# Fourier products of all heads gathered around the first head of a DeltaNet mixer

### Which function is being tuned?

```python
def gdn_chunked(q, k, v, beta, g, h0):
    ...
    a_mat = eye + jnp.where(pos[:, None] > pos[None, :], beta[..., :, None] * decay * kk, 0.0)
    gamma = jnp.exp(G)
    rhs = jnp.concatenate([beta[..., None] * v, (beta * gamma)[..., None] * k], axis=-1)
    sol = lax.linalg.triangular_solve(a_mat, rhs, left_side=True, lower=True, unit_diagonal=True)
    v_t, w = sol[..., :dv], sol[..., dv:]
    p_qk = jnp.einsum('bhnck,bhnmk->bhncm', q, k) * decay
    ...
    def step(h, xc):
        qg_c, pqk_c, vt_c, w_c, kd_c, gl_c = xc
        u = vt_c - jnp.einsum('bhck,bhkv->bhcv', w_c, h)
        o = jnp.einsum('bhck,bhkv->bhcv', qg_c, h) + jnp.einsum('bhcm,bhmv->bhcv', pqk_c, u)
        h = h * gl_c[..., None, None] + jnp.einsum('bhck,bhcv->bhkv', kd_c, u)
        return h, o
    ...

def mixer_output(o, z, f, g_onorm, w_out):
    ...
    gd = (rmsnorm(o, g_onorm) * jax.nn.silu(zz)).reshape(b, l, GDN_W).astype(z.dtype)
    ff = f.reshape(b, l, FOURIER_GROUPS, FOURIER_GC).astype(jnp.float32)
    fr = jnp.fft.fft2(ff, axes=(1, 3), norm='ortho').real.reshape(b, l, FOURIER_W).astype(z.dtype)
    return jnp.concatenate([gd, fr], axis=-1) @ w_out
```

### What does the change do?

All heads' Fourier work is done in stages -1 and 0, in the scan's banks S0 and S1, which no scan uses yet. The positions' products are made for 129 of the 256 positions, cosine and sine parts apart; the other positions are formed from the difference of the two on VectorE. The q products and the two VectorE operations that use them go behind the last level (but for the last head). The output's normalization goes behind the first level's masked copy, its gate behind the second level, its low part behind the third. The rows of gains are written out through a transpose, two rows at a time; their coefficients are worked out earlier.

```diff
 def fnet_channels(m):            # TensorE
-    m.wait("vb_ok", 8)
+    if m.h == 0:
+        pe.wait_ge(c2_in, 16)
+    m.last("f_mid_ok")
     for t in range(2):
-        last = mm(ps[:, B_A, 256 * t:256 * t + 256], qzf[:, 2 * HEADS + m.h, P * t:P * t + P], dft_c)
+        last = mm(ps[:, B_S0, 256 * t:256 * t + 256], qzf[:, 2 * HEADS + m.h, P * t:P * t + P], dft_c)
 def fnet_positions(m):
     m.wait("f_mid_ok")
-    m.wait("p_half")
-    for n, (f, t) in enumerate(((0, 0), (0, 1), (1, 0), (1, 1))):
-        last = mm(ps[:, B_B, 0:SEQ], f_mid[:, t, P * f:P * f + P], dft_t[:, f, t, :], n == 0, n == 3)
+    m.last("f_v")
+    for f in range(2):
+        for t in range(2):
+            last = mm(ps[:, B_S1, SEQ * f:SEQ * f + P + 1], f_mid[:, t, P * f:P * f + P],
+                      dft_t[:, f, t, 0:P + 1], t == 0, t == 1)
...
 # TensorE, order of the stages (the lines of the scan, b, stay where they are)
 if not m:
     if a:
+        fnet_channels(fn[0])
         transposed(a, None)
+        fnet_positions(fn[0])
+        fnet_channels(fn[1])
...
 y_level(m, 0)
+if first: fnet_positions(fn[1])
 token_k(m, 0, a)
+if first: fnet_channels(fn[2])
 x_level(m, 0)
 token_k(m, 1, a)
+if first: fnet_positions(fn[2])
 y_level(m, 1)
+if first: fnet_channels(fn[3])
 query_decays(m)
 x_level(m, 1)
+if first: fnet_positions(fn[3])
...
 y_level(m, 2)
+if first: fnet_channels(fn[4])
 x_level(m, 2)
+if first: fnet_positions(fn[4])
...
 y_level(m, 3)
+if first: fnet_channels(fn[5])
 x_level(m, 3)
-token_v(m, 1)
+if first: fnet_positions(fn[5])
+if i == HEADS - 1:
+    token_v(m, 1)
 if b: scan_read(b, 6)
-products_q(m)
+if first: fnet_channels(fn[6])
+if i == HEADS - 1:
+    products_q(m)
+else:
+    token_v(m, 1)
 if b: scan_write(b, 6)
 y_level(m, 4)
 if b: scan_read(b, 7)
-fnet_channels(m)
+if first:
+    fnet_positions(fn[6])
+    fnet_channels(fn[7])
 x_level(m, 4)
 if b: scan_write(b, 7)
-fnet_positions(m)
+if first: fnet_positions(fn[7])
+if i < HEADS - 1: products_q(m)
 solve_w(m)
...
 # ScalarE
 def fnet_mid(m):
-    nc.scalar.activation(flat(f_mid[:]), ps[:, B_A, :], ACT.Copy).then_inc(hs["f_mid_ok"], 1)
+    nc.scalar.activation(flat(f_mid[:]), ps[:, B_S0, :], ACT.Copy).then_inc(hs["f_mid_ok"], 1)
+def fnet_even(m):
+    m.wait("f_b")
+    m.last("f_v")
+    nc.scalar.activation(sq_o[:, 0:P + 1], ps[:, B_S1, 0:P + 1], ACT.Copy).then_inc(hs["f_even"], 1)
...
 # VectorE
 def fnet_out(m):
-    m.wait("f_b")
-    m.last("f_hi")
-    nc.vector.tensor_copy(f_out[:], ps[:, B_B, 0:SEQ]).then_inc(hs["f_v"], 1)
+    m.wait("f_even")
+    m.last("f_lo")
+    nc.vector.tensor_tensor(f_out[:, 0:P + 1], sq_o[:, 0:P + 1], ps[:, B_S1, SEQ:SEQ + P + 1],
+                            ALU.add).then_inc(hs["f_v"], 1)
+    nc.vector.tensor_tensor(f_out[:, P + 1:SEQ], sq_o[:, P - 1:0:-1],
+                            ps[:, B_S1, SEQ + P - 1:SEQ:-1], ALU.subtract).then_inc(hs["f_v"], 1)
...
 # VectorE, order (in stage 0 the heads' fnet_out and fnet_lo stand between the levels)
-if was:
-    output(was)
-    output_lo(was)
 level_Y(m, 0)
 if b: scan_u(b, 1)
+if was: output_root(was)
 token_k(m, 0, 0)
...
+if was: output_gate(was)
 level_Y(m, 2)
...
+if was: output_lo(was)
 level_Y(m, 3)
...
 level_T(m, 3)
-query_half(m)
+if i == HEADS - 1: query_half(m)
 if b: scan_state(b, 6)
-query_matrix(m)
+if i == HEADS - 1: query_matrix(m)
 level_Y(m, 4)
...
 level_S(m, 4)
-fnet_out(m)
-fnet_lo(m)
+if i < HEADS - 1:
+    query_half(m)
+    query_matrix(m)
...
 # GpSimd
-def gain_out(n, s, coefs_done):
-    pool.wait_ge(coef_ok, coefs_done)
-    pool.dma_start(gain_rows[n].rearrange("(k p) -> p k", p=P), post_g[:, s, :],
-                   allow_slow_non_contiguous=True).then_inc(row_out, 16)
+def gain_out(pair):
+    pool.wait_ge(row_ok, pair + 1)
+    pool.dma_start(gain_rows[2 * pair:2 * pair + 2].rearrange("n (k p) -> (n k) p", p=P), row_sb[:])\
+        .then_inc(row_out, 16)
```

More of the change, by code:

```diff
@@ L223, in build_layer @@
         cs = sb("cs", [P, KT, 2], R_LATE + 2048)
+        row_sb = sb("row_sb", [32, P], R_LATE + 2304)
         pick = sb("pick", [P, 2, 32], R_LATE + 3072)
@@ L392, in build_layer @@
         row_out, gr_ok = sem("row_out"), sem("gr_ok")
+        post_ok, row_T, row_ok = sem("post_ok"), sem("row_T"), sem("row_ok")
         coef_ok, y_scaled, ln_ok, acc3_zero = sem("coef_ok"), sem("y_scaled"), sem("ln_ok"), sem("acc3_zero")
@@ L413, in build_layer @@
             "kT": 2, "kd_ok": 2, "kbg_ok": 2, "vT": 2, "vb_ok": 8, "gam_mm": 1, "gam_exp": 1, "qg_ok": 1, "dT_mm": 1,
-            "dT_exp": 1, "qk_mm": 1, "p_half": 1, "p_ok": 3, "f_a": 1, "f_mid_ok": 1, "f_b": 1, "f_v": 1, "f_hi": 1,
+            "dT_exp": 1, "qk_mm": 1, "p_half": 1, "p_ok": 3, "f_a": 1, "f_mid_ok": 1, "f_b": 1, "f_even": 1, "f_v": 2, "f_hi": 1,
             "f_lo": 1,
@@ L557, in _ @@
             pool.sem_inc(mod_ok, 1)
-            def gain_out(n, s, coefs_done):
-                pool.wait_ge(coef_ok, coefs_done)
-                pool.dma_start(gain_rows[n].rearrange("(k p) -> p k", p=P), post_g[:, s, :],
-                               allow_slow_non_contiguous=True).then_inc(row_out, 16)
+            def gain_out(pair):
+                pool.wait_ge(row_ok, pair + 1)
+                pool.dma_start(gain_rows[2 * pair:2 * pair + 2].rearrange("n (k p) -> (n k) p", p=P), row_sb[:])\
+                    .then_inc(row_out, 16)
             def gain_in(n, dst):
-                pool.wait_ge(row_out, 16 * max(2, n + 1))
+                pool.wait_ge(row_out, 16 * (n // 2 + 1))
                 pool.dma_start(dst, gain_rows[n:n + 1, :].to_broadcast([P, D])).then_inc(gr_ok, 16)
-            gain_out(0, 0, 4)
-            gain_out(1, 1, 4)
+            gain_out(0)
             pool.wait_ge(units_done, PART_SLOTS + 2 * S_KV.weight - 8)
@@ L577, in _ @@
                 pool.dma_start(x_again[:, t, :], src).then_inc(x_re, 16)
+            gain_out(1)
             pool.wait_ge(mod_ok, 16)
@@ L596, in _ @@
                 strict_beta(Head(pool, h))
-            gain_out(2, 1, 6)
             pool.wait_ge(hs["qk_mm"], HEADS)
@@ L601, in _ @@
             nc.gpsimd.memset(acc3[:], 0.0).then_inc(acc3_zero, 1)
-            gain_out(3, 1, 7)
             gain_in(3, gr[:, 0, :])
@@ L696, in mixer_act, with fnet_between @@
             act.wait_ge(norm_ok, 2 * HEADS)
+            fn = [Head(act, h) for h in range(HEADS)]
+            def fnet_between(h):
+                fnet_even(fn[h])
+                if h + 1 < HEADS:
+                    fnet_mid(fn[h + 1])
+                fnet_hi(fn[h])
             for i in range(-1, HEADS + 1):
                 a, m, b = heads_of(act, i)
+                first = i == 0
+                if first:
+                    fnet_mid(fn[1])
+                    fnet_even(fn[0])
+                    fnet_hi(fn[0])
                 was = Head(act, i - 2) if i >= 2 else None
@@ L703, in mixer_act @@
                     out_root(was)
+                if not m and a:
+                    fnet_mid(fn[0])
+                if first:
+                    fnet_between(1)
+                    fnet_between(2)
+                if m:
+                    query_decays(m)
+                if first:
+                    fnet_even(fn[3])
+                    fnet_hi(fn[3])
+                if a:
+                    transposed(a)
+                if first:
+                    fnet_mid(fn[4])
+                if was:
                     out_hi(was)
                 if m:
[L706 to L709, removed]
+                    if first:
+                        fnet_even(fn[4])
+                        fnet_hi(fn[4])
                     values(m, 0)
                     gamma_rows(m)
+                    if first:
+                        fnet_mid(fn[5])
+                        fnet_even(fn[5])
+                        fnet_hi(fn[5])
                     values(m, 1)
-                    fnet_mid(m)
+                    if first:
+                        fnet_mid(fn[6])
+                        fnet_between(6)
                 if i == HEADS - 1:
@@ L729, in mixer_act @@
                 if m:
-                    fnet_hi(m)
+                    if first:
+                        fnet_even(fn[7])
+                        fnet_hi(fn[7])
                     w_out_of(m)
@@ L752, in split_hi, with post_row @@
                                      ACT.Copy).then_inc(hi_ready, 1)
+            def post_row(pair):
+                act.wait_ge(row_T, pair + 1)
+                if pair:
+                    act.wait_ge(row_out, 16 * pair)
+                nc.scalar.activation(row_sb[:], ps[0:32, 7, 0:P], ACT.Copy).then_inc(row_ok, 1)
             def square(n, src, column):
@@ L792, in ffn_round @@
                             nc.scalar.preload_act_table_set("natural_log_exp_and_others")
+                    if sums is not None and sums[0] == 0 and u == 5:
+                        post_row(0)
                     if row is not None and u == 20:
@@ L974, in _ @@
```

(132 more changed lines are left out.)

1 line of the change is left out of this document (removed).

### What did one profiled run look like?

The page is one execution under the profiler, slowest core; times in us unless marked ns, Lnnn a source line. Parts: engine busy times, 40 slices in busy tenths (PEclk is TensorE's granted clock), DMA queues, the critical chain, the costliest instruction groups (busy, mean ns, idle before and its releaser), DMA issues. The chain is left out here.

```text
span 3137.9 us, 44120 instructions
## 1 busy us (share of the span) xinstructions
PE 3018.2 (96%) x18262; PEld 2492.7 (79%) x18262; DVE 1801.8 (57%) x1977; ACT 965.7 (31%) x1211; POOL 22.6 (1%) x27
## 2 busy tenths in 40 slices
PE   5899999999999999998979999999998999999998
PEld 3588888888888888887868898777777888888887
DVE  3337565675555656555665464666655665565666
ACT  3222222222212122221343345222234433343433
POOL 0000000000000000000000000000000000000000
PEclk9999999999999999999989999999999999999999
DMA  8835444454544657567723353000154555555554
GB/s 316 294 104 189 146 162 148 152 196 136 171 151 148 247 189 274 198 217 177 287 63 94 108 164 105 2 2 2 64 171 143 183 192 187 187 183 191 182 193 135
DMA packets 305077, 506.05 MB, mean 161 GB/s; under 512 B 8253, under 2 KB 227909, under 8 KB 289061
## 3 DMA queue, kind: packets, MB, share of 16 engines
q1 hardware_dynamic: 302624, 494.73, 47.3%
q0 software_dynamic: 1472, 8.85, 0.8%
q10 hardware_dynamic: 836, 0.33, 0.0%
HBM read 501.75 MB, written 2.13 MB: 161 GB/s over the span
## 5 line engine op out<-in xcount | busy, mean ns | idle before, releaser
L1959 PE MATMUL ps<-xn,parts 128*128 128x512 f32 (+1 forms) x9008 | 1796.2, 361 | 16.4 <-DVE parts L1311 13.8
L1959 PEld LDWEIGHTS ps<-xn,parts 128*128 128x128 f32 x9008 | 1521.5, 189 | 290.1 <-issue 18.3
L1311 DVE TENSOR_TENSOR parts<-raw,parts 128x1024 fp32r<-128x1024 f32 x642 | 767.7, 1221 | 448.8 <-ACT parts L751 448.5
L751 ACT ACTIVATE parts<-raw 128x1024 fp32r<-128x1024 f32 x642 | 664.1, 1055 | 1114.6 <-PE ps L1959 889.6
L1959 PE MATMUL ps<-parts,h_parts 128*128 128x512 f32 x3168 | 729.5, 390 | 1.6 <-DVE h_f L1339 1.5
L1959 PEld LDWEIGHTS ps<-parts,h_parts 128*128 128x128 f32 x3168 | 591.5, 188 | 135.2 <-issue 6.1
L1327 DVE SCALAR_TENSOR_TENSOR macc<-raw,cs,macc 128x2048 f32<-128x2048 f32 x150 | 348.1, 2346 | 0.0
L1421 DVE TENSOR_TENSOR acc<-acc,ps 128x512 f32<-128x512 f32 x160 | 110.0, 687 | 212.4 <-PE ps L1959 212.4
L774 ACT ACTIVATE h_parts<-h_f 128x512 fp32r<-128x512 f32 (+1 forms) x42 | 35.1, 837 | 351.6 <-DVE h_f L1386 351.6
L1386 DVE TENSOR_TENSOR h_f<-silu_g,ps 128x1024 f32<-128x1024 f32 x20 | 24.4, 1222 | 140.5 <-PE ps L1959 140.5
L1959 PE MATMUL ps<-parts,xn 128*128 128x512 f32 x384 | 91.7, 394 | 0.0
(11 more groups left out here) (220 smaller groups left out, 1257.1 us busy)
## 6 DMA issues: line engine op xcount, KB each, us to landing
raw<-in_w_mod SPq DMA_DIRECT2D x144, 1024.0 KB, 5.4
raw<-in_w_gate SPq DMA_DIRECT2D x88, 1024.0 KB, 5.1
raw<-in_w_up SPq DMA_DIRECT2D x88, 1024.0 KB, 5.1
raw<-in_w_down SPq DMA_DIRECT2D x88, 1024.0 KB, 5.1
raw<-in_w_in SPq DMA_DIRECT2D x41, 1024.0 KB, 5.3
raw<-in_w_out SPq DMA_DIRECT2D x16, 1024.0 KB, 5.1
gr<-gain_rows POOLq DMA_DIRECT2D x3, 1024.0 KB, 7.6
x_in<-in_ctx SPq DMA_DIRECT2D x2, 1024.0 KB, 6.8
```

The lines of the kernel that those rows point to most:

```text
L751: nc.scalar.activation(parts[:, unit % PART_SLOTS, 0, :], raw[:, slot, b * UNIT:(b + 1) * UNIT], ACT.Copy).then_inc(hi_ready, 1)
L1311: nc.vector.tensor_tensor(parts[:, pslot, 1, :], raw[:, slot, b * UNIT:(b + 1) * UNIT], parts[:, pslot, 0, :].bitcast(F32), ALU.subtract)\
L1959: return nc.tensor.matmul(o, lhsT, rhs, start=start, stop=stop)
```

### How long did it take before?

| | before |
|---|---|
| three runs, us | 3140.58, 3143.63, 3143.86 |
| median, us | 3143.63 |
| profiled execution, us | 3139.69 |
| its span, us | 3137.9 |
| TensorE matmul busy | 3018.2 us (96%) |
| VectorE busy | 1801.8 us (57%) |
| ScalarE busy | 965.7 us (31%) |
| mean granted TensorE clock | 0.983 |

### What did the forecast say?

TensorE was taken to set the mixer's pace. Gains of 18.2 us (Fourier work) and 9.5 us (VectorE order), less 9 us for the first head, made 18.7 us less: 3125 us, between 3114 and 3136.

### Faster or slower?

Run time went down by 1.3%.

| | before | after |
|---|---|---|
| runs, us | median 3142.11 (3134.81 to 3143.86, 4 runs) | median 3100.84 (3098.02 to 3102.22, 4 runs) |
| ratio after/before | | 0.9872, 95% interval 0.9854 to 0.989 |
| profiled execution, its span | 3139.69, 3137.9 | 3100.32, 3098.5 |
| mean granted clock | 0.983 | 0.991 |
| TensorE / VectorE / ScalarE busy | 3018.2 / 1801.8 / 965.7 | 2997.1 / 1797.2 / 967.0 |

The kernel is 1.28% faster, 41 us by the medians; the two spans differ by 39.4. TensorE's matmul time fell by only 21.1 us, so nearly half of the gain must be idle time.

What follows compares the result with a forecast made beforehand.

Steps and rivals of the forecast that it cites:

- the two mechanisms in the heads: Mixer heads: Fourier work leaving TensorE's queue gives back 18.2 us; the new order on VectorE gives 9.5 us.
- The write of gains: Rows of gains, now going through a transpose: claimed to cost under 0.5 us either way.
- Fourier work leaving heads 1 to 7: TensorE in the mixer: 3.03 us of products removed per head, 2.6 us a head given back, 18.2 us.
- four products of channels: Part of each head's Fourier work on TensorE in heads 1 to 7: 1.08 us of the 3.03 us removed.
- The output's operations: VectorE: moved behind the first level's g_Y and the third level, saving 9.5 of TensorE's 10.5 us wait over six heads.
- The first head: First head and the stage ahead: all heads' Fourier work, 16.5 us on TensorE, partly fills idle time; costs 9 us.
- the low clock: First head and the stage ahead: mean granted clock 0.75 for matrix products, one reason for taking a 9 us cost.

### Why was the prediction wrong?

Forecast were 3125 us, a gain of 18.7, between 3114 and 3136; measured were 3100.84 us, a gain of 41. The direction and the two mechanisms in the heads were right. Two things made most of the rest: a transfer that the forecast had put at next to nothing, and a clock that it had left out.

A stage is here the stretch from one head's first solve product to the next head's.

**The main cause of the measured gain** is in the heads: from the first to the last head's first solve product the kernel takes 35.2 us less (240.71 instead of 275.95). Of these 27.4 are less work and waiting on TensorE at full clock (17.7 from the Fourier and q products, 9.7 from the output's operations on VectorE), 7.8 mostly clock; 7.1 us go back in the first head. **The main cause of the miss** is the write of gains, about 14.0 us ahead of the mixer, none of it forecast; the clock is the second.

**The write of gains, "under 0.5 us either way": this step failed.** The forecast gave no reason for this figure. In the kernel before, the two transfers of 8 KB, number by number, were issued just ahead of the next feed-forward weights. Between 1435 and 1450 us the DMA engines moved 5 to 41 GB/s, a load of weights was used 24.1 us after its issue where it now is after 5.2, ScalarE sat idle 28.8 us up to it where it now does 10.0, and TensorE stood idle for 10.6 us and ran at half clock (0.50, 1.2 GHz) when it began again. The mixer starts 10.4 us earlier in the profile after, though up to 1400 us, where both kernels have the same instructions, that profile ran 3.6 us later: the write is worth 14.0 us there. With the new write alone in the kernel before, it became 16.9 us faster (ratio 0.9951, 0.9934 to 0.9967), 14.4 in the same reckoning. With the old form of write alone put back into the whole change, as early as before, the kernel took 3110.35 us instead of 3100.84, and the mixer started 9.8 us later, 12.2 in this reckoning. Whether the form alone does it, or the form together with its early time, these runs do not part: the new write is issued some 25 us later. Its 16 KB landed 2.5 us after issue, the old form's 20.3. The Trainium skill, "DMA: Bandwidth & Descriptors", "Rules for kernel authors", says that a non-contiguous last dimension lowers to one descriptor per element and advises rearranging it. No run here shows the descriptors; with the advice the trace agrees, by the 2.5 us beside the 20.3.

**Fourier work leaving heads 1 to 7, taken as 2.6 us each, 18.2 in all: right.** TensorE was busy 36.91 of 39.00 us there and lost 3.03 us of products. At full clock, a stage of the kernel before takes 39.13 us (in the profile with the gains alone changed), and with Fourier and q products moved alone 36.45: 2.7 us. Over the seven heads it is 17.7 us, with every stage at full clock. (The forecast's four products of channels are two in the program and four records in the trace; their 1.08 us are read rightly.)

**The output's operations, 9.5 us in all: right at full clock.** With them moved alone a stage takes 37.22 us, 1.9 less than 39.13, in four stages (stage 5 taken like 2 to 4); it is 1.4 in the sixth and 0.7 in the last: 9.7 us. The two gains add up: 39.13 - 2.7 - 1.9 = 34.5, and the whole change has 34.53.

**The first head, taken as 9 us: 7.1 measured.** That idle time takes in most of the moved work was right: TensorE's busy time grew by 10.5 us there (28.35 to 38.83), the stretch by 7.1 (34.88 to 41.96). That it came out cheaper owes something to the clock, which rose from 0.90 to 1.00: work laid into idle time also kept the clock up. The forecast had counted the low clock against the change.

**The clock: a term missing from the sum.** The forecast saw a mean clock of 0.91 in the middle heads and gave it no price; the 39.00 us that it read there as a head were a window, while that stage took 41.04. TensorE's wait of 2.1 us ahead of the first X products was followed by over 6 us at a granted clock of 0.50 (in stage 2 from about 2032.5 to 2039 us, where the 32 X products took 1.98 us instead of 1.15). Stages 2, 3 and 4 took 41.13, 41.07 and 41.04 us at 0.92, and 39.13 at 1.00: 2 us each. With stages 5 (1.1, at full clock, most of it idle time) and 6 (39.37 at 0.96 against 38.59 at 1.00, 0.8) this makes 7.8 us in the profiled execution, and all of it is gone after. That the idle time brings the clock down, and not some timer, is shown both ways: with four useless products laid into that wait in the kernel before, stages 2, 3 and 4 ran at 1.00 (39.14, 39.15, 39.15 us) and the kernel was 5.0 us faster (ratio 0.9986, 0.9976 to 0.9995) for more work; with the wait put back into the whole change, stages 3, 4 and 5 fell to 0.95 and took 37.21 to 37.44 us, where stage 2, with the same wait but a full clock, took 36.45, and without the wait it is 34.5. The Trainium skill, "TensorE: Matmul & The Clock Gate", "HAM oscillation — how this bites in real kernels", tells of kernels in which waits between bursts bring TensorE back to the lower clock again and again; the trace agrees, here with waits as short as 2.1 us.

The sum again, from the two profiles: 14.0 (gains) - 3.6 (the start up to 1400 us) + 27.4 (heads at full clock; 27.7 forecast) + 7.8 (clock, and the idle time in stage 5) - 7.1 (first head) + 0.8 (behind the heads) = 39.3 us, against 39.4 between the spans.

**What is open.** How much the clock costs differs from one execution to the next: the same mixer took 310.83 us in one profile and 304.85 in another. Where the 3.6 us up to 1400 us come from was not followed up. The parts alone sum by their medians to 16.9 + 10.0 + 9.3 = 36.2 us, the whole to 41; but the whole was timed against a kernel before with a median of 3142.11 us in 4 runs, the parts against one of 3136.86 in 11, and against that one 3100.84 us would be a gain of 36.0. How two small writes slow the loads' packets is not visible in the trace. How much the q products' new place does by itself was not tried.

### What carries over to other kernels?

Where an engine is busy end to end, work taken out of its queue comes back nearly one for one, and its few waits can cost twice: once for the wait and again for a half clock behind it, so price both from the granted clock of short windows. A tiny transfer that nobody waits for can still hold up the loads that everybody waits for: look at the DMA share beside the GB/s around it, and try whole rows at a quieter time, even at the price of a transpose.

### What did the runs show of the hardware?

- A wait of 2.1 us on TensorE was followed in stages 2, 3 and 4 of the kernel before by over 6 us at a granted clock of 0.50, though the engine was busy again (the stages' mean was 0.92); the same wait left the clock at 1.00 in its stage 5, and in stage 2 of the whole change with the output's operations put back (36.45 us).
- Behind two writes of 8 KB in single numbers the DMA engines' share stood at 0.75 to 1.04 for 15 us while 5 to 41 GB/s moved; in the next two windows of 5 us it was 116 and 411 GB/s. The time was that of the loads' packets: 366 of them with 0.37 MB took 94.0% of the engines' time, where 2359 with 4.85 MB took 89.0% in the kernel after.
- A write of 16 KB in single numbers took 20.3 us from issue to landing among loads of weights, one of whole rows, issued 25 us later among such loads, 2.5 us.
- Four of the profiled kernels issue a scattered write of gains in stage 5, and there that stage is longer than a stage at full clock of the same mixer: 40.27 against 39.13 us in the kernel before, 40.92 against 37.22 with the output's operations alone, 38.44 against 36.45 with the Fourier work alone, 41.19 against 39.15 with the useless products. In all but the Fourier work alone, part of it is idle time that the profile calls "issue"; with the output's operations alone and with the Fourier work alone, part is clock (0.96 and 0.91). In the four kernels without that write, stage 5 has no length of its own: 34.54 us in two of them, 39.79 at a clock of 0.96 beside 39.95 and 39.82 at 0.96 with the gains alone, and 37.21 at 0.95 beside 37.44 and 37.37 with the output's operations put back. The write may have held back TensorE's instructions; this was seen side by side, not tested by itself.
